# Turning the 32x32 corners on VectorE at level 32 of a triangular inversion

## The chip, the cores and the metric

The program runs on one core of one Trainium2 chip. The metric is the device time of one execution in microseconds (us). The kernel before took 787.18 us, the median of three runs (786.71 to 787.57). The profile is one further execution, whose own time was 788.39 us for a span of 786.7 us from the first to the last instruction. Engines are named as in the profile: PE is TensorE's matrix multiply, PEld its weight load, DVE is VectorE, ACT is ScalarE, POOL is GpSimd, SP is the engine that issues most DMAs.

## What is computed

The reference is one decoder layer on 256 tokens of width 1024 in float32. One input projection feeds three branches (causal attention with 8 heads of 64, an RWKV-7 mixer with 8 heads of 64, and a causal pooling mixer). Their gated sum is projected and added to x. Then a mixture of 32 experts follows (top 2 of 8 in one of 4 groups) and a final norm.

```python
def step(state, inp):                      # the RWKV-7 recurrence, per token
    r_t, w_t, k_t, v_t, a_t, b_t = inp
    sa = jnp.einsum('bhvk,bhk->bhv', state, a_t)
    state = (state * w_t[:, :, None, :] + sa[..., None] * b_t[:, :, None, :]
             + v_t[..., None] * k_t[:, :, None, :])
    return state, jnp.einsum('bhvk,bhk->bhv', state, r_t)
```

The kernel does this recurrence in two chunks of 128 tokens. Within a chunk the terms `sa` depend on each other through a strictly lower triangular 128x128 matrix A, so `sa` comes from a multiplication by (I - A)^-1. There are 16 such matrices (2 chunks x 8 heads), and it is their inversion that the change touches.

## The kernel before

All engines run their own instruction list and meet through semaphores. PE writes into eight PSUM banks. `FILLS` lists in order every use of a bank ("fill"); four banks serve the fills marked 0 and four those marked 1. PE counts `full` up when a fill is done, and the engine that empties a bank counts `drained` of that bank up. `wait_full` and `wait_drained` are waits on these.

The inversion works by doubling (L650 to L692 on PE). Each of the 16 matrices is split into two diagonal 64x64 halves, one on partitions 0 to 63 and one on partitions 64 to 127, and both are handled at once. `tri` holds the inverse of the diagonal blocks found so far and `triT` its transpose; they lie side by side as `tri_pair`. At level `size` of `LEVELS = (2, 4, 8, 16, 32)` the blocks of that size are joined in pairs: PE forms A x tri into the fill `A{size}_g` (L660), ACT copies that into `triA` (L1141), PE forms tri x triA into the fill `T{size}_g` (L671), and DVE copies the new corners under a mask into `tri` (L1488). The 16 matrices go in four groups `g` of four. For the next level the transpose must follow too: DVE transposes `tri` in blocks of 32x32 in place (`turn`, L1469, 128 partitions x 256 elements), which is all there is to it as long as a block is not larger than 32, since the transposed corner then lies in the same 32x32 block. PE waits for the semaphore `turned` before it uses `triT`.

Level 32 is handled in another way. Its new corner is a 32x32 block at rows 32 to 63 and columns 0 to 31 of each half, and its transpose belongs to rows 0 to 31 and columns 32 to 63, on another quarter of the partitions. So PE also computes the transposed product, triA x triT, into the other half of the bank (L674), and DVE copies both under one mask, 128x512 elements, into `tri_pair` (L1496).

Then PE joins the two 64x64 halves: `A64_g` (L684), which reads `tri` of the upper partitions, is copied by ACT (L1150), and `U_g` (L691), which reads `triT` of partitions 0 to 63, is copied by ACT into `invT` (L1155). POOL copies the two diagonal halves of `triT` into `invT` (L497) after it has waited for the drains of T32_0 to T32_3 and of two attention fills (L494); `invT` is first read by PE at L756, after 181 us. SP loads the piece gA0 after `U_3` (L362).

Behind the inversion DVE has the softmax of the attention: a reciprocal (L1500) and four multiplications of the probabilities (L1504, two of 128x512 and two of 128x1024 elements), of which the first two release PE's transposes `pT` of the heads 0 to 3 (L699) and the last two those of the heads 4 to 7. PE's own list has these right after `U_3`. Then come the products with V (L712, L715), the first product of the recurrence (L737), and the gate projections (L532). After the trunk the expert weights stream through four places of 4 MB; each transfer (L377) waits until a group of matmuls (L949 or L982) has freed its place.

Of the kernel before, what the change touches and what calls it, by code (L numbers as in the profile page):

```python
# [12 lines left out]
P = 128  # L13
# [46 lines left out]
LEVELS = (2, 4, 8, 16, 32)  # L60
# [39 lines left out]
def trunk_and_experts(nc, x, head, trunk, shared, exp_w1, exp_w3, exp_w2, final_norm_g, out):  # L100
    with ExitStack() as ctx:


        start = (nc.sbuf_base + 63) // 64 * 64
# [90 lines left out]
        tri_pair = blk(8, 2).rearrange("p (x n t) -> p x n t", x=2, n=16)  # L195
        tri, triT = tri_pair[:, 0], tri_pair[:, 1]
        triA = blk(12).rearrange("p (n t) -> p n t", n=16)
# [63 lines left out]
        s = {n: ctx.enter_context(nc.semaphore(n)) for n in SEMS}  # L261

        def bank(name):
            return ps[:, BANK[name], :]

        def wait_full(eng, *names):
            for name in names:
                eng.wait_ge(full, FULL[name])

        def wait_drained(eng, *names):  # L270
            for name in names:
                eng.wait_ge(drained[BANK[name]], USE[name] + 1)
# [163 lines left out]
        def _(g):  # L436
# [24 lines left out]
            for lev in range(6):  # L461
                b = 1 << lev
# [29 lines left out]
            nc.gpsimd.memset(invT[64:P, :, 0:64], 0.0).then_inc(s["corner_ok"], 1)  # L492
            g.wait_ge(s["corner_ok"], 1)
            wait_drained(g, "T32_0", "T32_1", "T32_2", "T32_3", "at4", "at5")  # L494
            for half in range(2):
                rows = slice(64 * half, 64 * half + 64)
                nc.gpsimd.tensor_copy(invT[rows, :, rows], triT[rows, :, :]).then_inc(s["diag_ok"], 1)  # L497
# [10 lines left out]
        def _(pe):  # L508
# [28 lines left out]
            b = open_fill("lora")  # L537
            for k in range(KD):
                need("raw_a" if k % 2 else "raw_v", k // 2 + 1)
                for i in range(2):  # L540
                    mm = pe.matmul(b[:, i * T:(i + 1) * T], head_w(k, i), h_raw[:, k, :],  # L541
                                   start=(k == i == 0), stop=(k == KD - 1), skip_group_check=True)
# [5 lines left out]
            b = open_fill("ssb")  # L548
# [9 lines left out]
            for i in range(2):  # L558
                u, b = open_fill(f"u{i}"), open_fill(f"a{i}")
                ends = {}  # L560
                for c in range(2):
# [3 lines left out]
                                          start=True, stop=True)  # L565
# [9 lines left out]
            for i in range(2):  # L575
                b = open_fill(f"ss{i}")
# [32 lines left out]
            for c in range(TT):  # L609
                b = open_fill(f"vn{c}")  # L610
                for t in range(CT):
                    mm = pe.transpose(b[:, t * P:(t + 1) * P], v_[:, t, c * P:(c + 1) * P], ident[:])
                close_fill(f"vn{c}", mm)
            for name, src, sem in (("bn", bt, "bt_ok"), ("kn", kt, "kt_ok")):
                need(sem, 1)
                b = open_fill(name)
                for t in range(CT):
                    mm = pe.transpose(b[:, t * P:(t + 1) * P], src[:, t, 0:P], ident[:])
                close_fill(name, mm)
            need("bonin_ok", 4)  # L620
            for i in range(2):
                b = open_fill(f"bon{i}")
# [10 lines left out]
            halves = (slice(0, 64), slice(64, P))  # L633

            for n in range(0, 16, 2):
# [6 lines left out]
                t, first = n // 8, n % 8  # L642
                w = need_piece("av")
                b = open_fill(f"av{t}") if first == 0 else bank(f"av{t}")
                for k in (first, first + 1):
                    mm = pe.matmul(b, hT[:, k, t * P:(t + 1) * P], w[:, k, :], start=(k == 0), stop=(k == KD - 1))  # L646
# [3 lines left out]
            for lev, size in enumerate(LEVELS):  # L650
                for g in range(4):
                    b = open_fill(f"A{size}_{g}")
                    if size == 2:
                        need("tri_ok", g + 1)
                    else:
                        wait_drained(pe, f"T{size // 2}_{g}")
                    for n in range(4 * g, 4 * g + 4):
                        i = n % 4
                        for rows in halves:
                            mm = pe.matmul(b[rows, i * 64:(i + 1) * 64], sc[rows, n, 0, rows], tri[rows, n, :],  # L660
                                           start=True, stop=True)
                    close_fill(f"A{size}_{g}", mm)
                for g in range(4):
                    b = open_fill(f"T{size}_{g}")
                    wait_drained(pe, f"A{size}_{g}")
                    if size > 2:
                        need("turned", 4 * (lev - 1) + g + 1)
                    for n in range(4 * g, 4 * g + 4):
                        i = n % 4
                        for rows in halves:  # L670
                            mm = pe.matmul(b[rows, i * 64:(i + 1) * 64], triT[rows, n, :], triA[rows, n, :],  # L671
                                           start=True, stop=True)
                        for rows in halves if size == 32 else ():
                            mm = pe.matmul(b[rows, 256 + i * 64:256 + (i + 1) * 64], triA[rows, n, :], triT[rows, n, :],  # L674
                                           start=True, stop=True)
                    close_fill(f"T{size}_{g}", mm)

            high, low = halves
            for g in range(4):
                b = open_fill(f"A64_{g}")  # L680
                wait_drained(pe, f"T32_{g}")
                for n in range(4 * g, 4 * g + 4):
                    i = n % 4
                    mm = pe.matmul(b[low, i * 64:(i + 1) * 64], sc[high, n, 0, low], tri[high, n, :], start=True, stop=True)  # L684
                close_fill(f"A64_{g}", mm)
            for g in range(4):
                b = open_fill(f"U_{g}")
                wait_drained(pe, f"A64_{g}")
                for n in range(4 * g, 4 * g + 4):
                    i = n % 4  # L690
                    mm = pe.matmul(b[high, i * 64:(i + 1) * 64], triA[low, n, :], triT[low, n, :], start=True, stop=True)  # L691
                close_fill(f"U_{g}", mm)  # L692


            def pT(h):
                b = open_fill(f"pt{h}")
# [38 lines left out]
            b = open_fill("X0")  # L735
            for h in range(H):
                mm = pe.matmul(heads_out(b, h), sc[:, h, 2, :], vn[:, 0, h * DH:(h + 1) * DH], start=True, stop=True)  # L737
# [16 lines left out]
            b = open_fill("SA0")  # L754
            for h in range(H):
                mm = pe.matmul(heads_out(b, h), invT[:, h, :], xs[0][:, h * DH:(h + 1) * DH], start=True, stop=True)  # L756
# [3 lines left out]
            for i, name in enumerate(("pw", "pw1")):  # L760
                b = open_fill(name)
                for c in range(2):
                    mm = pe.matmul(b[:, c * T:(c + 1) * T], poolw[:, 2 * i + c, :], pz[:, 2 * i + c, :],
                                   start=True, stop=True)
# [4 lines left out]
            b = open_fill("St")  # L769
# [22 lines left out]
            b = open_fill("SA1")  # L792
# [502 lines left out]
        def _(v):  # L1295
# [7 lines left out]
            def free(ins, name):  # L1303
                ins.then_inc(drained[BANK[name]], 1)

            def need(sem, n):
                v.wait_ge(s[sem], n)
# [156 lines left out]
            def masks(lev):  # L1464
                return level_mask[:, lev, :, :].bitcast(I32)

            def turn(out, first, g):

                return v.transpose(out[:, 4 * g:4 * g + 4, :].rearrange("p n t -> p (n t)"),  # L1469
                                   first[:, 4 * g:4 * g + 4, :].rearrange("p n t -> p (n t)"))  # L1470

            for n in range(16):
                wait_full(v, f"sc{n}")
                ins = v.tensor_tensor(sc[:, n, :, :].rearrange("p m t -> p (m t)"), bank(f"sc{n}"), flat_mask, ALU.mult)
                free(ins, f"sc{n}")
                if n % 4 == 3:
                    wait_drained(v, f"sc{n}")
                    for rows in (slice(0, 64), slice(64, P)):
                        v.copy_predicated(triT[rows, n - 3:n + 1, :], masks(0)[rows, 1].unsqueeze(1).to_broadcast([64, 4, 64]),
                                          sc[rows, n - 3:n + 1, 0, rows]).then_inc(s["triT_ok"], 1)  # L1480
                    need("triT_ok", n // 2 + 1)
                    turn(tri, triT, n // 4).then_inc(s["tri_ok"], 1)

            for lev, size in enumerate(LEVELS[:-1]):
                for g in range(4):
                    name = f"T{size}_{g}"
                    wait_full(v, name)
                    free(v.copy_predicated(tri[:, 4 * g:4 * g + 4, :], masks(lev + 1)[:, 0].unsqueeze(1).to_broadcast([P, 4, 64]),  # L1488
                                           bank(name)[:, 0:256].rearrange("p (n t) -> p n t", n=4)), name)
                for g in range(4):  # L1490
                    wait_drained(v, f"T{size}_{g}")
                    turn(triT, tri, g).then_inc(s["turned"], 1)
            for g in range(4):
                name = f"T32_{g}"
                wait_full(v, name)
                free(v.copy_predicated(tri_pair[:, :, 4 * g:4 * g + 4, :],  # L1496
                                       masks(len(LEVELS)).unsqueeze(2).to_broadcast([P, 2, 4, 64]),
                                       bank(name).rearrange("p (x n t) -> p x n t", x=2, n=4)), name)
            need("exp_ok", 1)
            link(v.reciprocal(asum[:], asum[:]))  # L1500
            for heads in (slice(0, 4), slice(4, H)):
# [308 lines left out]
```

## Time and profile before

| | |
|---|---|
| median of 3 runs | 787.18 us (786.71 to 787.57) |
| the profiled execution | 788.39 us, span 786.7 us |
| PE busy | 619.7 us (79%), 4263 matmul records |
| DVE busy | 178.7 us (23%), 375 instructions |
| ACT, POOL busy | 109.3 us (14%), 28.9 us (4%) |
| DMA | 245.80 MB, 312 GB/s over the span |
| the inversion's levels (L660 to L691) | 133.5 to 158.7 us |
| granted clock of PE, mean | 0.904 of full speed |

Busy time is the sum over an engine's instructions. A float32 matmul of the program shows as two matmul records, so a line that issues 32 matmuls has 64. "Idle before" is the time an engine stood before an instruction, with what released it. The chain of work that ended last is followed back from the last instruction, at each step to what released it.

### The profile page before, as it was taken

The numbers are of one execution on the slowest core, as the hardware profiler recorded it, in microseconds if no ns is written. First come the engines' busy times: TensorE is split into PE (matmuls) and PEld (weight loads), VectorE is DVE, ScalarE is ACT, GpSimd is POOL, SyncE is SP. The second block draws the span as 40 slices with busy tenths as digits, with TensorE's granted clock in tenths as the row PEclk, the third lists the DMA queues.
The fourth block names the chain that finished last, engine by engine and source line by source line (L and its number), as shares of the span: only waits on it lengthen the run. The fifth ranks groups of instructions, "written<-read, shape, count | busy, mean of one in ns | idle before, by whom it ended". The sixth has DMA issues, their size and how long they took to land.

```text
span 786.7 us, 9817 instructions
## 1 busy us (share of the span) xinstructions
PE 619.7 (79%) x4263; PEld 378.3 (48%) x4263; DVE 178.7 (23%) x375; ACT 109.3 (14%) x238; POOL 28.9 (4%) x79
## 2 busy tenths in 40 slices
PE   7999999999999999999937747646646656656655
PEld 6888865988888888474203213113113112122111
DVE  1548466760100353144101001001001001001001
ACT  2224041341011020132000000000000000000002
POOL 8200000020000000000000000000000000000000
PEclk9999999999999999999968978978978878878878
DMA  9824430042343269569999999999999999999995
GB/s 375 370 107 154 168 107 1 4 162 107 126 164 139 107 267 423 232 254 411 441 426 431 433 432 435 426 430 432 433 438 427 430 432 433 438 427 430 432 410 206
DMA packets 16529, 245.80 MB, mean 312 GB/s; under 512 B 1776, under 2 KB 1776, under 8 KB 7152
## 3 DMA queue, kind: packets, MB, share of 16 engines
q1 hardware_dynamic: 16320, 245.05, 74.8%
q8 instruction: 26, 0.43, 0.2%
q10 hardware_dynamic: 144, 0.26, 0.1%
q14 instruction: 7, 0.06, 0.0%
q0 software_dynamic: 32, 0.00, 0.0%
HBM read 244.26 MB, written 1.05 MB: 312 GB/s over the span
## 4 chain that ended last, share of the span: by engine, by line
PE 58%; DMA 35%; SPq 3%; DVE 2%; issue 1%; ACT 0%; POOLq 0%; DVEq 0%
DMA ring<-in_exp_w_dram 35%; PE ps L532 26%; PE ps L949 9%; PE ps L982 5%; PE ps L851 4%; SPq L425 2%; PE ps L646 2%; PE ps L541 1%; PE ps L671 1%; PE ps L660 1%; PE ps L630 1%; PE ps L963 1%; PE ps L930 1%; SPq L377 1%; DMA arena<-in_head_dram 0%
## 5 line engine op out<-in xcount | busy, mean ns | idle before, releaser
L949 PE MATMUL ps<-ring,xg 128*32 128x512 f32 x512 | 132.1, 705 | 58.0 <-DMA arena<-in_exp_w_dram 58.0
L532 PE MATMUL ps<-hT,ring 128*128 128x256 f32 x704 | 154.0, 380 | 0.1
L532 PEld LDWEIGHTS ps<-hT,ring 128*128 128x128 f32 x704 | 133.4, 190 | 19.7 <-issue 1.3
L949 PE MATMUL ps<-late,xg 128*32 128x512 f32 x224 | 62.2, 718 | 47.7 <-DMA ring<-in_exp_w_dram 47.7
L949 PEld LDWEIGHTS ps<-ring,xg 128*32 128x32 f32 x512 | 30.7, 127 | 110.1 <-DMA arena<-in_exp_w_dram 64.1
L982 PE MATMUL ps<-ring,hidT 128*32 128x512 f32 x192 | 57.2, 763 | 18.0 <-DMA arena<-in_exp_w_dram 18.0
L949 PE MATMUL ps<-arena,xg 128*32 128x512 f32 x224 | 62.9, 725 | 0.0
L1713 DVE TENSOR_TENSOR hid<-silu,ps 128x512 f32<-128x512 f32 x8 | 5.5, 688 | 251.6 <-PE ps L949 251.6
L949 PEld LDWEIGHTS ps<-late,xg 128*32 128x32 f32 x224 | 15.1, 129 | 93.4 <-issue 74.0
L982 PE MATMUL ps<-late,hidT 128*32 128x512 f32 x96 | 28.7, 765 | 18.0 <-DMA ring<-in_exp_w_dram 18.0
L982 PE MATMUL ps<-arena,hidT 128*32 128x512 f32 x152 | 35.5, 699 | 0.9 <-DVE hidT L1718 0.9
L982 PEld LDWEIGHTS ps<-ring,hidT 128*32 128x32 f32 x192 | 12.9, 136 | 37.4 <-issue 18.9
L1031 PE MATMUL ps<-y_rows,selT 128*128 128x512 f32 x56 | 25.9, 605 | 5.7 <-DVE y_rows L1721 5.7
L851 PE MATMUL ps<-ring,gm 128*128 128x512 f32 (+1 forms) x80 | 28.2, 508 | 0.0
L1227 ACT ACTIVATE xg<-ps,shared_sb 128x128 f32<-128x128 f32 x28 | 8.0, 368 | 137.5 <-PE ps L919 137.5
L1721 DVE COPY y_rows<-ps 128x512 f32<-128x512 f32 x7 | 4.8, 692 | 95.7 <-PE ps L982 95.7
L919 PE MATMUL ps<-selp,gm 128*128 128x128 f32 x224 | 26.2, 275 | 0.0
L919 PEld LDWEIGHTS ps<-selp,gm 128*128 128x128 f32 x224 | 25.6, 192 | 0.0
L982 PEld LDWEIGHTS ps<-late,hidT 128*32 128x32 f32 x96 | 7.4, 136 | 36.8 <-issue 36.8
L504 POOL TENSOR_SCALAR gm<-gm,final_rstd 128x512 f32<-128x512 f32 x1 | 1.6, 1582 | 609.0 <-DVE final_rstd L1742 609.0
L1250 ACT ACTIVATE silu<-ps 128x512 f32<-128x512 f32 x8 | 4.8, 595 | 121.1 <-PE ps L949 121.1
L1031 PEld LDWEIGHTS ps<-y_rows,selT 128*128 128x128 f32 x56 | 10.1, 189 | 22.1 <-DVE y_rows L1721 12.1
(337 smaller groups left out, 715.6 us busy)
## 6 DMA issues: line engine op xcount, KB each, us to landing
ring<-in_exp_w_dram SPq DMA_DIRECT2D x20, 4096.0 KB, 24.2
arena<-in_exp_w_dram SPq DMA_DIRECT2D x10, 4096.0 KB, 28.6
ring<-in_trunk_dram SPq DMA_DIRECT2D x18, 2048.0 KB, 8.5
late<-in_exp_w_dram SPq DMA_DIRECT2D x9, 4096.0 KB, 19.6
ring<-in_exp_w_dram SPq DMA_DIRECT2D x4, 2048.0 KB, 11.2
arena<-in_exp_w_dram SPq DMA_DIRECT2D x3, 2048.0 KB, 10.6
arena<-in_exp_w_dram SPq DMA_DIRECT2D x8, 512.0 KB, 10.9
late<-in_exp_w_dram SPq DMA_DIRECT2D x8, 512.0 KB, 6.6
```

The source lines that it names most:

```text
L377: sp.dma_start(place, expert_pair(m // 2, number)).then_inc(arrived, 16)
L425: sp.dma_start(last_rows(pairs)[:, half, k0 - 2:k1 - 2, e, :], expert_rows(2, last + e)[:, k0:k1, half * 512:(half + 1) * 512]).then_inc(l ...
L532: mm = pe.matmul(b[:, i * T:(i + 1) * T], w[:, k, (c0 + i) * P:(c0 + i + 1) * P], rhs[:, k, :], start=(k == 0), stop=(k == nk - 1))
L541: mm = pe.matmul(b[:, i * T:(i + 1) * T], head_w(k, i), h_raw[:, k, :], start=(k == i == 0), stop=(k == KD - 1), skip_group_check=True)
L630: return pe.matmul(bank(f"sc{n}")[:, m * T:(m + 1) * T], (bt, kt)[m][rows, h // 2, c * P:(c + 1) * P], ar[rows, h // 2, c, :, :].rearrange ...
L646: mm = pe.matmul(b, hT[:, k, t * P:(t + 1) * P], w[:, k, :], start=(k == 0), stop=(k == KD - 1))
L851: mm = pe.matmul(b[:, 0:cols], merged[:, k, t * P:(t + 1) * P], w[:, k, c0 % BW:c0 % BW + cols], start=(k == 0), stop=(k == KD - 1))
L919: mm = pe.matmul(ps[:, to, kk * P:(kk + 1) * P], xhat[:, t, k, :], selp[:, t, :, :].rearrange("p e c -> p (e c)"), start=(t == 0), stop=(t ...
L949: mm = pe.matmul(ps[strip(e), 4 + g, :], xg[b][:, k, strip(e)], w[:, k, :], start=(k == 0), stop=(k == KD - 1))
L982: mm = pe.matmul(ps[strip(e), 5 + n, :], hidT[:, k, strip(e)], w, start=(k == 0), stop=(k == HC - 1))
L1031: pe.matmul(ps[:, 2 * t + half, :], selT[b][:, t * P:(t + 1) * P], y_rows[:, half * 512:(half + 1) * 512], start=False, stop=False, skip_g ...
L1227: ins = a.activation(xg[b][:, k, :], ps[:, source, k * P:(k + 1) * P], ACT.Copy, scale=g2_rows[:, k:k + 1])
```

## The change

At level 32 PE computes only the fill's first half: the transposed products of L674 are gone. DVE's loop over the levels now covers all five: the masked copy of level 32 is the same 128x256 copy into `tri` as in the other levels. In place of `turn`, the new `turn_corner(g)` issues two transposes on DVE, each of 32 partitions x 4 matrices x 32 columns: the corners on partitions 32 to 63 go to partitions 0 to 31 of `triT`, and those on 96 to 127 to 64 to 95. They come after all four masked copies. PE's `U_g` waits for the turns of its group (`turned` at 16 + 2g + 2), and POOL waits for all eight (`turned` at 24) ahead of its copies of `triT`. The loops over `A64_g` and `U_g` are written as functions and called in the same order.

```diff
             wait_drained(g, "T32_0", "T32_1", "T32_2", "T32_3", "at4", "at5")
+            g.wait_ge(s["turned"], 24)
             for half in range(2):
...
-                        for rows in halves if size == 32 else ():
-                            mm = pe.matmul(b[rows, 256 + i * 64:256 + (i + 1) * 64], triA[rows, n, :], triT[rows, n, :],
-                                           start=True, stop=True)
                     close_fill(f"T{size}_{g}", mm)
...
                 b = open_fill(f"U_{g}")
                 wait_drained(pe, f"A64_{g}")
+                need("turned", 16 + 2 * g + 2)
                 for n in range(4 * g, 4 * g + 4):
...
+            def turn_corner(g):
+
+                for first in (0, 64):
+                    v.transpose(triT[first:first + 32, 4 * g:4 * g + 4, 32:64],
+                                tri[first + 32:first + 64, 4 * g:4 * g + 4, 0:32]).then_inc(s["turned"], 1)
+
...
-            for lev, size in enumerate(LEVELS[:-1]):
+            for lev, size in enumerate(LEVELS):
                 for g in range(4):
                     name = f"T{size}_{g}"
                     wait_full(v, name)
...
                 for g in range(4):
                     wait_drained(v, f"T{size}_{g}")
-                    turn(triT, tri, g).then_inc(s["turned"], 1)
-            for g in range(4):
-                name = f"T32_{g}"
-                wait_full(v, name)
-                free(v.copy_predicated(tri_pair[:, :, 4 * g:4 * g + 4, :],
-                                       masks(len(LEVELS)).unsqueeze(2).to_broadcast([P, 2, 4, 64]),
-                                       bank(name).rearrange("p (x n t) -> p x n t", x=2, n=4)), name)
+                    if size < 32:
+                        turn(triT, tri, g).then_inc(s["turned"], 1)
+                    else:
+                        turn_corner(g)
             need("exp_ok", 1)
```

## Rows read from the trace of the kernel before

**Rows 1.** The page, part 4: chain that ended last, share by engine
```profile
PE 58%; DMA 35%; SPq 3%; DVE 2%; issue 1%; ACT 0%; POOLq 0%; DVEq 0%
```

**Rows 2.** Chain in order of time: start us, duration us, engine and line
```profile
147.03 1.63 PE ps L671 x56
...
149.19 1.87 PE ps L660 x64
...
152.62 0.23 issue
...
155.32 0.73 DVE arena L1496
...
156.82 2.07 DVE gm L1504
...
159.03 1.50 PE ps L699 x12
...
161.60 0.85 PE ps L699 x6
...
386.55 7.05 PE ps L949 x64
...
394.20 31.05 DMA ring<-in_exp_w_dram
...
464.26 9.22 PE ps L949 x64
```

**Rows 3.** PE: line L674 (ns min/median/max, first and last start); timeline of L691
```profile
L674 PE MATMUL ps<-arena x64: 218/218/267, 151.0 to 155.1; 64*64 64x64 f32 x64
...
156.81 1.85 PE L691 MATMUL ps<-arena 64*64 64x64 f32 x29
```

**Rows 4.** DVE, four lines: ns min/median/max, first and last start us, forms
```profile
L1421 DVE SCALAR_TENSOR_TENSOR gm<-ps,dist x8: 281/281/292, 105.8 to 107.2; 128x128 f32<-128x128 f32 x8
...
L1418 DVE SCALAR_TENSOR_TENSOR gm<-ps,dist x8: 415/416/425, 96.7 to 99.0; 128x256 f32<-128x256 f32 x8
...
L1479 DVE COPY_PREDICATED arena<-level_mask,arena x8: 435/442/449, 115.1 to 133.4; 64x256 f32<-64x256 int32 x8
...
L1469 DVE STREAM_TRANSPOSE arena<-arena x20: 401/404/445, 116.0 to 150.6; 128x256 f32<-128x256 f32 x20
```

**Rows 5.** Timeline of DVE: start us, us, line, operation, out<-in, count [idle before]
```profile
127.02 0.91 DVE L1479 COPY_PREDICATED arena<-level_mask,arena 64x256 f32<-64x256 int32 x2
...
137.80 1.42 DVE L1469 STREAM_TRANSPOSE arena<-arena 128x256 f32<-128x256 f32 x4
...
149.23 0.45 DVE L1488 COPY_PREDICATED arena<-level_mask,ps 128x256 f32<-128x256 int32 x1 [0.33 <-PE ps L671]
...
155.94 0.23 DVE L1500 RECIPROCAL asum<-asum 128x16 f32<-128x16 f32 x1
...
158.80 1.52 DVE L1504 TENSOR_TENSOR gm<-gm,asum 128x512 f32<-128x512 f32 x1
...
160.25 1.21 DVE L1504 TENSOR_TENSOR gm<-gm,asum 128x1024 f32<-128x1024 f32 x1
```

**Rows 6.** Timeline of POOL, and the DVE work POOL waits for last
```profile
156.39 3.38 POOL L497 COPY arena<-arena 64x1024 f32<-64x1024 f32 x2 [72.36 <-DVE arena L1496]
...
780.32 0.16 DVE L1742 RECIPROCAL final_rstd<-small 128x1 f32<-128x1 f32 x1 [0.47 <-ACT small L1240]
...
780.67 1.58 POOL L504 TENSOR_SCALAR gm<-gm,final_rstd 128x512 f32<-128x512 f32 x1 [608.99 <-DVE final_rstd L1742]
```

**Rows 7.** Last matmuls before a stop; stretches with PEclk third from last
```profile
745.31 0.60 PE L949 MATMUL ps<-ring,xg 128*32 128x512 f32 x2
...
452.85 0.60 PE L949 MATMUL ps<-arena,xg 128*32 128x512 f32 x2
...
748.00:749.00 1.00, 0.00 (x0) 0.00 (x0) 0.00 (x0) 0.00 (x0) 0.00 (x0) 0.73 1.22 524
457.40:458.40 1.00, 0.00 (x0) 0.00 (x0) 0.00 (x0) 0.00 (x0) 0.00 (x0) 0.96 0.99 426
```

More of the change, by code:

```diff
@@ L672, in _, with last_A @@
                                            start=True, stop=True)
-                        for rows in halves if size == 32 else ():
-                            mm = pe.matmul(b[rows, 256 + i * 64:256 + (i + 1) * 64], triA[rows, n, :], triT[rows, n, :],
-                                           start=True, stop=True)
                     close_fill(f"T{size}_{g}", mm)
             high, low = halves
-            for g in range(4):
+            def last_A(g):
                 b = open_fill(f"A64_{g}")
@@ L685, in _, with last_U @@
                 close_fill(f"A64_{g}", mm)
-            for g in range(4):
+            def last_U(g):
                 b = open_fill(f"U_{g}")
                 wait_drained(pe, f"A64_{g}")
+                need("turned", 16 + 2 * g + 2)
                 for n in range(4 * g, 4 * g + 4):
@@ L692, in _ @@
                 close_fill(f"U_{g}", mm)
+            for g in range(4):
+                last_A(g)
+            for g in range(4):
+                last_U(g)
             def pT(h):
@@ L1491, in _ @@
                     wait_drained(v, f"T{size}_{g}")
-                    turn(triT, tri, g).then_inc(s["turned"], 1)
-            for g in range(4):
-                name = f"T32_{g}"
-                wait_full(v, name)
-                free(v.copy_predicated(tri_pair[:, :, 4 * g:4 * g + 4, :],
-                                       masks(len(LEVELS)).unsqueeze(2).to_broadcast([P, 2, 4, 64]),
-                                       bank(name).rearrange("p (x n t) -> p x n t", x=2, n=4)), name)
+                    if size < 32:
+                        turn(triT, tri, g).then_inc(s["turned"], 1)
+                    else:
+                        turn_corner(g)
             need("exp_ok", 1)
```

## The prediction

> **What bounds the kernel now.** I read the page's chain first. It gives TensorE 58% of the span and the DMA of expert weights 35% [rows 1]. The chain in order of time then shows two regimes [rows 2]. Up to 393.8 us it lies almost wholly on PE. From 394.20 it is a loop in which a 4 MB transfer of some 29 to 31 us is issued when a group of matmuls ends, and the next group waits for it. The change sits in the first regime, in the last levels of the inversion (150.9 to 161.6 us). Every transfer of the loop is released by a matmul that comes later, so I take it that a shift of the chain at 161.6 reaches the end whole, whichever its sign.
>
> In that stretch the chain leaves PE once. VectorE's last masked copy starts at 155.32, then come the reciprocal and the softmax scaling of L1504, and PE's transposes of the probabilities (L699, called pT here) start at 159.03 [rows 2]. PE had ended its own work at 156.81 + 1.85 = 158.66 [rows 3]. So DVE binds by 0.37 us and PE is close behind: work taken from PE alone is worth nothing here, and the question is when DVE starts L1500.
>
> **What goes.** PE loses the 64 records of L674 [rows 3]. A level of 64 records takes 1.87 us on the chain (A32 from 149.19 on) [rows 2], so about 1.9 us. DVE's copies of level 32 shrink from 512 to 256 elements, 0.73 to 0.446 us [rows 2, 5], and each starts earlier, because its matmuls are half as many.
>
> **Where the last copy then stands.** T32 starts at 149.19 + 1.87 = 151.06. A level without a stall takes 1.87, but T16 took 149.19 - 147.03 = 2.16: after 56 of its 64 records PE stood for 0.3 us, and in T32 it stands again at 152.62 [rows 2], by the timeline after 53 records. From the one stall to the other are 8 + 64 + 53 = 125 matmul records. That reads as a stall by place in the instruction stream, and I expect it at the same place again, now inside the last group of the halved T32. So T32 ends at 151.06 + 2.16 = 153.22 and the last copy runs, as that of T16 does [rows 5], 0.04 us behind: 153.26 to 153.71. Were the stall gone, all would be 0.29 earlier.
>
> **What is added: eight turns on DVE.** Each takes 32 partitions x 128 elements. No such row exists, so I bound it. Four whole turns (256 elements) take 1.42 us with 0.404 each, so one starts every 0.339 us, ahead of the end of the last [rows 4, 5]. 128 elements less are worth 415 - 281 = 0.134 us [rows 4]. Low end: 0.339 - 0.134 = 0.205 from start to start. But these turns differ in one thing. They alternate between partitions 32 to 63 into 0 to 31 and 96 to 127 into 64 to 95. The only pair in the trace that changes its first partition is L1479 (rows 0 to 63, then 64 to 127, no wait between): 0.91 us for two of 0.442, so the second starts 0.47 later, about 0.036 after the first has ended, with no overlap [rows 4, 5]. A turn that stands alone takes 0.445 in place of 0.404 [rows 4]. Taken value: 0.445 - 0.134 = 0.311 long, 0.347 from start to start. High end, if half the elements cost as much as all: 0.481. The taken value is from the row nearest in kind.
>
> The Trainium skill, VectorE: DVE Perf Modes, section Two Vector instructions with no wait between them, says that a Vector instruction whose input or output begins in another group of 32 partitions than the last one's is held until all earlier ones have finished. The pair of L1479 agrees. By that rule all eight turns and the reciprocal behind them are held.
>
> **The sum on DVE.** Copy ends 153.71, first turn at 153.74, last turn ends at 153.74 + 7 x 0.347 + 0.311 = 156.48; in the kernel before the work ended at 155.32 + 0.73 = 156.05. There the reciprocal started 0.11 ahead of that end (155.94 [rows 5]); behind a turn of other partitions it starts 0.04 after it, 0.15 more. So DVE's scaling stands at +0.43 + 0.15 = +0.58 us: the turns eat the whole gain.
>
> **PE.** From T32's end to the end of U was 158.66 - 155.32 = 3.34 us, so U would end at 156.6. Its new wait for the turns of its own group (behind it stands all of PE) is met for groups 0 to 2. U_3 must wait for the last turn at 156.48 and then takes some 0.5: PE is free at 157.0, 1.7 us earlier than before, and waits for DVE. The gA0 load that waits for U_3 leaves earlier too; its piece is used some 50 us later.
>
> **POOL.** The added wait on POOL stands ahead of its two copies of L497; what is behind it (the load and broadcast of the final weights, and PE's SA0 after 180 us) has more than 15 us to spare. The copies themselves matter. They and L1504 take turns: an L1504 of 1024 elements takes 1.21 us when POOL is quiet (160.25), and 2.07 at 156.82, where a copy runs; the 512 of 158.80 take 1.52 [rows 2, 5]. Before, POOL's first copy started at 156.39, 0.34 after DVE's end and 0.18 after the first L1504, so one POOL copy fell ahead of the second L1504, which pT waits for. Now the order can flip. POOL's last wait was followed by two more waits in its code (L494); the new one on the turns is the last. In the one place where POOL waits last for DVE it starts 0.19 after it (780.48 to 780.67) [rows 6]. L1504 starts at 0.04 + 0.23 + 0.04 = 0.31 after the last turn. So I expect POOL ahead: both its copies (0.88 each: 156.39 + 3.38 less the end of the L1504 at 158.89) run before the second L1504 ends. That ends at 156.48 + 0.19 + 0.88 + 0.61 + 0.88 + 1.21 = 160.25, and pT starts 0.14 later, at 160.4 in place of 159.03: +1.37. The fourth L1504 ends no later for the flip, and the next transposes (161.60) had a slack of 0.07 behind PE's own work [rows 2]. So +1.3.
>
> The Trainium skill, SBUF — State Buffer, section Who interferes with whom, says that a Vector instruction with two SBUF inputs and a GpSimd one that reads SBUF block each other whole, and that order of issue decides who blocks. The rows of L1504 agree in size. By the rule the order alone is worth one POOL copy.
>
> **Forecast.** The profiled run took 788.39 for a span of 786.7; its successor would be 789.7. Against the median of 787.18: **788.5 us**, +1.3. A measurement of this kernel can tell about 0.2% (1.6 us; the three runs span 0.9), so this is no change, on the slow side.
>
> **Rivals.**
> - Clock. PE now idles from 157.0 to 160.4, 3.4 us. Its granted clock was 1.00 (2.4 GHz) all through this stretch. In the expert loop it falls to 1.2 GHz some time after PE stops: in the shortest of the twelve stops I read at 748.46, 2.55 us after PE's last matmul ended at 745.91, in the longest at 458.3, 4.9 us after 453.45; four of the twelve came within 3.4 us [rows 7]. It decides from an idle of about 2.6 us. Price: a group of 64 matmuls takes 9.22 instead of 7.05 when it starts at the lower clock [rows 2], so 2.2 us: 790.7, slower. For it: the idle is new. Against: eight of twelve stops outlasted 3.4 us.
> - Order kept. L1504 gets in ahead of POOL as before. Then only DVE's +0.58 less the 0.07 of slack: 787.7. PE idles 2.6 us, at the very edge. For it: the margin is only 0.12 us and hangs on one row of POOL.
> - Turns overlap. Start to start 0.205, no hold: first turn at 153.60, end at 153.60 + 7 x 0.205 + 0.27 = 155.3, 0.75 ahead of before: 786.4 (786.1 without PE's stall). For it: whole turns do overlap. Against: L1479.
> - Turns cost as much as whole ones, 0.481 apart: DVE at +1.65, 788.8, or 789.6 with POOL ahead.
>
> **Chances.** POOL ahead, clock kept (forecast): 0.32. POOL ahead, clock falls: 0.16 (four of twelve of that case). Order kept: 0.26. Turns overlap: 0.15. Turns at full price: 0.06. Others 0.05. The range reaches from the overlapping turns less the spread of a run, 786.0, to the full-price turns, 789.6, and leaves out the fallen clock (0.16) and little below. Slower by over 0.2% (above 788.75): the fallen clock, most of the full price, and nearly a third of the forecast, in which the spread carries it over: 0.32. Faster by over 0.2% (below 785.6): 0.04. The rest, 0.64, is the same.
>
> **What would show it.** L674 gone, and PE idle of 2.5 to 3.5 us before L699. The last 256-element masked copy at about 153.3. Eight turns, each some 0.31 long and 0.35 apart (0.2 apart: the third rival; 0.48: the fourth). POOL's first copy before or after the first L1504, and that L1504 at 0.7 or about 1.5 us long. The granted clock at 1.00 from 157 to 168, or 0.50. The loop after 394 shifted as a whole. I am wrong if the shift at 161.6 doesn't reach 394, or if the stall of PE wanders.

## The result and the profile after

The changed kernel takes 790.0 us (median of 7, 789.57 to 790.9) where the kernel before takes 787.18 (7 runs, 786.27 to 787.57): ratio 1.0041, 95% interval 1.0031 to 1.0051. It is slower by 2.8 us, and the interval of the ratio leaves out 1. The time lies outside the range of 786.0 to 789.6 and on the other side of 0.2% than forecast. The profiled run took 789.9 us for a span of 788.2.

One point of the text on the kernel before was told the wrong way round: `A64_g` reads `tri` of partitions 0 to 63, and `U_g` reads `triT` of partitions 64 to 127. So PE's new wait is for the second turn of each group; the counts and times of the prediction don't depend on it.

The chain in order of time of the changed kernel (start us, duration us, engine and line; L661 and L672 are the levels' matmuls, L1480 the new turns, L1512 the scaling, L704 is pT, L742 the product behind the attention):

```profile
132.64 2.01 PE ps L661 x64
...
145.85 1.87 PE ps L672 x64
147.72 1.87 PE ps L661 x64
...
154.31 0.30 DVE arena L1480
154.61 0.03 issue
154.64 0.27 DVE asum L1508
...
156.29 2.06 DVE gm L1512
...
158.49 2.79 PE ps L704 x12
...
166.90 1.93 PE ps L742 x16
...
395.43 31.13 DMA ring<-in_exp_w_dram
```

The timeline of the same stretch on PE, DVE and POOL:

```profile
158.49 2.79 PE L704 MATMUL ps<-ident,gm 128*128 128x128 f32 x12 [3.08 <-DVE gm L1512]
...
151.97 2.64 DVE L1480 STREAM_TRANSPOSE arena<-arena 32x128 f32<-32x128 f32 x8
154.64 0.25 DVE L1508 RECIPROCAL asum<-asum 128x16 f32<-128x16 f32 x1
154.93 1.43 DVE L1512 TENSOR_TENSOR gm<-gm,asum 128x512 f32<-128x512 f32 x1
...
154.78 2.48 POOL L498 COPY arena<-arena 64x1024 f32<-64x1024 f32 x2 [71.64 <-DVE arena L1480]
```

And stretches of 1 us, with PE's busy time second and its granted clock third from last:

```profile
155.00:156.00 1.00, 0.40 (x7) 0.27 (x5) 1.00 (x1) 0.53 (x2) 0.94 (x2) 1.00 0.00 0
156.00:157.00 1.00, 0.00 (x0) 0.00 (x0) 1.00 (x2) 0.00 (x0) 1.00 (x1) 0.57 1.46 270
157.00:158.00 1.00, 0.00 (x0) 0.00 (x0) 1.00 (x1) 0.00 (x0) 0.69 (x2) 0.50 0.40 131
162.00:163.00 1.00, 1.00 (x10) 0.67 (x7) 0.93 (x4) 0.00 (x0) 0.00 (x0) 0.51 0.86 346
163.00:164.00 1.00, 1.00 (x14) 0.83 (x14) 0.90 (x6) 0.61 (x2) 0.00 (x0) 1.00 1.04 426
```

The two profiles are compared best from the start of T32, since they differ ahead of it for reasons that aren't the change's (this one is 0.90 us ahead when the inversion begins, and PE's stalls in T8 and T16 are absent; over all the profiles below, with the change and without it, the inversion begins between 132.0 and 133.5 us). T32 starts at 147.72 + 1.87 = 149.59, in the kernel before at 151.06. To pT it is 158.49 - 149.59 = 8.90 us, before 7.97 [rows 2]: **+0.93**. From pT to the product behind the attention it is 166.90 - 158.49 = 8.41 us, and 165.66 - 159.03 = 6.63 before: **+1.78**. Together +2.7, close to the difference of the medians (2.8). The same twelve records of pT take 2.79 us in place of 1.50 [rows 2]. The reason stands in the stretches: PE ends U at 155.41 and idles 3.08 us; the clock falls in the stretch with a mean of 0.57, that is at 156.14, and is back at 163.0. The loop's first transfer on the chain starts at 395.43, 1.23 us later than before [rows 2], as L742 does (166.90 against 165.66): what the trunk loses, the loop keeps. It is 1.2 and not 2.7 in this pair of profiles because this one was 1.47 us ahead at T32's start.

### The profile page after: what moved, and what is told of

The parts are those of the page before. It is cut to its first block, busy times and chain, and to the rows that moved or that the text cites. A ratio compares the mean times of both kernels' runs of the same rounds, so it can differ in the third digit from the quotient of the medians.

```text
span 788.2 us, 9698 instructions
## 1 busy us (share of the span) xinstructions
PE 619.5 (79%) x4199; PEld 377.8 (48%) x4199; DVE 180.7 (23%) x383; ACT 109.7 (14%) x238; POOL 29.9 (4%) x79
## 4 chain that ended last, share of the span: by engine, by line
PE 58%; DMA 35%; SPq 3%; DVE 2%; issue 1%; ACT 0%; POOLq 0%; DVEq 0%
DMA ring<-in_exp_w_dram 35%; PE ps L533 26%; PE ps L954 9%; PE ps L987 5%; PE ps L856 4%; SPq L425 2%; PE ps L647 2%; PE ps L661 1%; PE ps L542 1%; PE ps L672 1%; PE ps L631 1%; PE ps L968 1%; PE ps L704 1%; PE ps L935 1%; SPq L377 1%
```

## The experiments

I name a run by its label. The measured times are gathered in a table at the end of this part.

**Is it the clock?** e3_filler gives PE something to do in the gap:

```diff
             for g in range(4):
                 last_U(g)
+            filler = open_fill("pt0")
+            for _ in range(3):
+                pe.matmul(filler, ident[:], causal[:, :, :].rearrange("p m t -> p (m t)"), start=True, stop=True)
```

> The changed kernel with three more 128x512 matmuls on PE between U_3 and the first pT, into the bank that pT overwrites. They fill some 2.6 us of the 3.08 us in which PE idled. If the fallen clock is what the 1.8 us are (from the first pT to L742: 8.41 us in place of 6.63), the clock stays at 1.00, that stretch is back at 6.6 and the time is 790.0 - 1.8 = 788.2. If that stretch is long for another reason (ACT's copies, DVE, DMA), it stays at 8.4 and the time at 790.0, or above by what the filler pushes back.

The clock stays, and pT takes its old time. Timeline and stretches of e3_filler:

```profile
158.79 1.50 PE L707 MATMUL ps<-ident,gm 128*128 128x128 f32 x12 [0.31 <-DVE gm L1515]
...
156.00:158.00 2.00, 2.00 (x6) 0.76 (x4) 2.00 (x2) 0.12 (x1) 1.63 (x3) 1.00 0.81 160
158.00:160.00 2.00, 1.69 (x13) 1.25 (x12) 2.00 (x3) 0.66 (x2) 0.70 (x1) 1.00 0.92 385
```

The median is 788.55, 1.45 below the changed kernel, the ratio to the kernel before 1.0018 (1.0009 to 1.0026) in place of 1.0041, and the stretch from pT on is back at 6.53 us. Nothing but PE's idleness was changed, so the fallen clock is shown to be about half of the loss. The rest is that pT still starts later than before: 9.14 us after T32's start in place of 7.97.

**Does an idle do it without the change?** e6_before_delay3 and e6_before_delay1 leave the kernel before as it is and only make DVE late (delay1 has `range(1)`):

```diff
             need("exp_ok", 1)
+            for _ in range(3):
+                link(v.memset(blk(13), 0.0))
             link(v.reciprocal(asum[:], asum[:]))
```

> The kernel before with three idle fills of 128x1024 on DVE ahead of L1500 (1.1 us each), so that PE idles some 3 us ahead of pT, as in the changed kernel, but with its own U, which waits for nothing. POOL's copies are over by then, so pT is 2.6 us later, not 3.4. If an idle of 3 us is enough to drop the clock: 787.2 + 2.6 + 1.8 = 791.6, and PEclk of 0.50 around pT. If it takes the changed kernel's U with its waits as well: 789.8 with the clock at 1.00.

> The kernel before with one idle fill on DVE: pT some 1.1 us later, PE idle 1.4 us behind its own U. If the clock can fall at so short an idle behind the matmuls of A64 and U, the runs spread from 788.2 to 790.0. If it takes an idle of 2.5 us or more, as in the expert loop: all near 788.2.

Stretches of e6_before_delay3 (PE stops at 157.08), then of e6_before_delay1 (PE stops at 157.80 and resumes at 159.39):

```profile
157.00:158.00 1.00, 0.08 (x2) 0.00 (x0) 0.97 (x2) 0.40 (x2) 0.75 (x1) 1.00 0.00 0
158.00:159.00 1.00, 0.00 (x0) 0.00 (x0) 0.96 (x3) 0.00 (x0) 0.08 (x1) 0.65 1.44 279
```

```profile
159.00:160.00 1.00, 0.61 (x6) 0.64 (x7) 1.00 (x3) 0.05 (x1) 0.31 (x1) 1.00 0.65 147
160.00:161.00 1.00, 1.00 (x9) 0.96 (x6) 1.00 (x2) 1.00 (x3) 0.00 (x0) 0.64 0.78 328
```

With three fills the clock falls 1.2 us after the stop, and all five times (790.8 to 791.8) are those forecast for the fallen clock. So the waits inside the changed kernel's U aren't needed for it. With one fill, an idle of 1.59 us, the clock falls too, 2.5 us after the stop, when PE is already at work on pT; the eight times run from 788.5 to 790.2. The expectation that 2.5 us of idle are needed is refuted.

**Does it matter what PE did ahead of the idle?** e10_dense_then_idle has e3's three matmuls behind U in the kernel before, and five of the fills, so that an idle of 2.7 us follows dense matmuls. It was measured twice.

> The kernel before with three 128x512 matmuls (2.6 us) behind U_3 and five idle fills on DVE ahead of L1500, so that PE idles some 2.9 us as with three fills alone, but behind dense matmuls and not behind the 64x64 ones of U. If only the length of the idle counts, the clock falls as there, 1 to 2 us after PE stops, and the stretch from pT to L737 takes 8.4 us: 787.1 + 5.0 + 1.8 = 793.9. If it counts what ran ahead of the idle, the fall comes 2.5 us or more after the stop as in the expert loop, mostly too late: stretch 6.6 us, 792.1.

> The same kernel once more (dense matmuls, then 2.9 us of idle), for a second look at its clock and five more times. If dense work ahead of the idle keeps the clock: 1.00 around pT and times near 792.4, a part of them at most near 794.2. If the first look was chance and the idle alone decides as behind U, where all five times were those of a fallen clock: 0.50 around pT, and most times near 794.2.

The first profile, with PE idle from 160.47 to 163.20, shows no fall:

```profile
161.00:163.00 2.00, 0.00 (x0) 0.00 (x0) 1.97 (x4) 0.00 (x0) 0.00 (x0) 1.00 1.07 452
163.00:164.00 1.00, 0.80 (x8) 0.83 (x9) 1.00 (x3) 0.25 (x1) 0.00 (x0) 1.00 0.89 378
```

The second, with PE stopped at 159.82, shows one at 162.58, 2.8 us after the stop:

```profile
160.00:162.00 2.00, 0.00 (x0) 0.00 (x0) 1.93 (x4) 0.00 (x0) 0.00 (x0) 1.00 0.99 418
162.00:163.00 1.00, 0.45 (x3) 0.48 (x4) 1.00 (x3) 0.00 (x0) 0.00 (x0) 0.79 1.09 462
```

2.8 us is within what the expert loop shows: 2.6 to 4.9 us in the twelve stops of the prediction, and down to 2.0 us in the profiles of the experiments (e1_pool_late: stop at 455.70, fall at 457.75). Behind the 64x64 matmuls of A64 and U seven profiles have 0.6, 0.7, 1.2, 1.4, 2.5, 3.7 and 3.7 us. The four shortest are all behind the small matmuls and below all of the loop's, so what PE did ahead of the idle may well matter. But e10 has one fall in two profiles, and its times (792.7 to 795.1, then 792.7 to 793.7) lie between the two forecasts: that dense work keeps the clock isn't shown.

In four of the seven (e2_low_first, e8_two_turns, e4_no_turns and e6_before_delay1) the clock fell only after PE had resumed, in the midst of pT, and in e10_again as pT began. No run puts other matmuls in the place of pT's transposes, so what they did to the clock stays open.

**POOL.** e1_pool_late adds one wait to the changed kernel, e5_before_pool_late the same to the kernel before:

```diff
             g.wait_ge(s["turned"], 24)
+            g.wait_ge(s["prob_ok"], 4)
             for half in range(2):
```

> The changed kernel with POOL's two copies of L497 held back until all four L1504 are done. If POOL's copies got ahead of both L1504 that pT waits for (1.36 us for the first with its wait, 2.06 for the second, in place of 0.61 and 1.21), pT starts 1.6 us earlier. PE then idles 1.5 us in place of 3.1. With the clock kept: 790.0 - 1.6 - 1.8 = 786.6. With the clock fallen all the same: 788.4. If POOL costs nothing: 790.0.

> The kernel before with POOL's two copies held back until all four L1504 are done. The second L1504 no longer waits 0.85 us for POOL, but PE is busy with U until 0.37 us before pT, so pT gains 0.3 only: 786.7. If POOL's copy costs the whole 0.85: 786.2. If nothing: 787.1.

The four scalings take 3.56 us in e1 in place of 5.14, and PE's idle is down to 1.50 us. From T32's start to pT it is 7.82 us in place of 8.90: 1.1 earlier and not 1.6, because PE's stall cost 0.5 us inside T32 in this profile. The clock fell all the same, 0.6 us after PE's stop, the shortest of all. The twelve times run from 786.2 to 790.2: the low ones are near the forecast for a kept clock (786.6), the high ones above that for a fallen one (788.4). The profiled execution is one of the high ones (790.08), and from pT on it takes 9.04 us: the fall cost 2.4 us there. In the kernel before the same wait takes 0.64 us off the way to pT, where 0.3 was forecast; the other 0.3 is PE's shorter stall in T32. The time isn't told from no change (ratio 0.9994, 0.9985 to 1.0003).

**The turns.** e2_low_first orders them by partitions, all four of 96 to 127 first (PE's wait follows, `16 + g + 1`):

```diff
-                    else:
-                        turn_corner(g)
+            for first in (64, 0):
+                for g in range(4):
+                    turn_corner(g, first)
```

> The changed kernel with the eight turns in another order: the four from partitions 96 to 127 first, then the four from 32 to 63, so that the first partition changes twice and not eight times. If a turn is held because it changes partitions, they follow each other every 0.2 us and not every 0.334, and end 0.75 us earlier: pT at -0.75. PE idles 2.4 to 2.9 us: 789.2 with the fallen clock, 787.5 if it holds. If turns cost 0.334 in any order: 790.0.

In the chain of e2_low_first:

```profile
152.80 0.89 DVE arena L1478 x4
153.69 0.03 issue
153.72 0.88 DVE arena L1478 x4
```

Four turns take 0.89 us with the last one's 0.26 to 0.27: 0.205 from start to start. Between the two fours, where the partitions change, there is no overlap. In the changed kernel each turn starts 0.03 after the end of the last, every 0.334 us. That is the hold named in the prediction, shown with its price of 0.13 us a turn, 0.84 for the eight. The median is 789.35: the clock falls (3.7 us after the stop).

e4_no_turns takes the turns and the waits on them away:

```diff
-            g.wait_ge(s["turned"], 24)
...
-                need("turned", 16 + 2 * g + 2)
...
-                    else:
-                        turn_corner(g)
```

> The changed kernel without its eight turns and the two waits on them: the transposed corners of level 32 are not formed, and all that reads them computes with zeros in their place. DVE starts L1508 2.8 us earlier, POOL's first copy falls behind the first L1512 again, pT starts 3.5 us earlier right behind U, and the clock holds: 790.0 - 3.5 - 1.8 = 784.7. If PE's removed matmuls were worth nothing and the turns cost nothing: 790.

From T32's start to pT it is 6.63 us, 1.34 less than in the kernel before: so much PE's and DVE's shorter level 32 brings. It is 2.27 less than with the turns, not 3.5, since POOL still gets ahead of the first scaling (153.94 against 154.12). And in the profile the clock falls, at an idle of 1.16 us and 0.2 after PE had resumed. The median is 786.76 (785.5 to 788.6), with a ratio of 0.9991 (0.9981 to 1.0002): even free turns would hardly have made this change pay, with POOL ahead and the clock falling as here.

**Two turns in place of eight.** Two turns of 32x512 do the work of the eight. e8_two_turns has them alone, e7_two_turns_pool_late with POOL's copies held back, and e11_best_filler is e7 with one matmul of e3's kind. The waits on `turned` are set to match.

```diff
+            def turn_corners(first):
+                v.transpose(triT[first:first + 32, :, 32:64], tri[first + 32:first + 64, :, 0:32]).then_inc(s["turned"], 1)
...
+            for first in (64, 0):
+                turn_corners(first)
```

> The changed kernel with two turns of 32x512 in place of eight of 32x128, and POOL not held back. Turns of 1.44 us in place of 2.64: pT 1.2 us earlier, still behind both POOL copies, PE idle about 2.3 us. With the fallen clock 788.8, with the kept one 787.0. If POOL falls behind the first L1512: 0.8 less.

> The changed kernel with two turns of 32x512 in place of eight of 32x128, those of partitions 96 to 127 first, and POOL's copies held back behind L1512. Two turns of about 0.7 us take 1.45 in place of 2.64, and POOL's two copies no longer stand ahead of pT (1.6 us). pT starts 2.8 us earlier, PE idles some 0.9 us and the clock holds: 790.0 - 2.8 - 1.8 = 785.4, 0.2% faster than the kernel before. If a large turn costs 2.6 us for two: 786.6. If the clock falls all the same: 787.2.

> The version with two turns and POOL held back, with one more 128x512 matmul (0.87 us) on PE between U_3 and the first pT, where PE idles 0.83 us. If the clock falls there in a part of the executions (which would explain its runs from 785.4 to 789.0), the filler takes the slow ones away: all runs near 785.6 to 786.3, median 785.9, 0.15% faster than the kernel before. If the spread has another cause, it stays and the median with it at 787.2.

The two turns take 1.44 us together, 0.70 each (e7_two_turns_pool_late, line L1479; ns min/median/max, first and last start):

```profile
L1479 DVE STREAM_TRANSPOSE arena<-arena x2: 699/702/705, 153.6 to 154.4; 32x512 f32<-32x512 f32 x2
```

e8 comes to 788.89 as forecast for a fallen clock. e7 was forecast at 785.4; it keeps its clock in the profile, but its times spread from 785.4 to 789.0 with the median at 787.18. With the one matmul more, e11 runs from 785.48 to 786.79, 786.15 in the median: 0.9990 of the kernel before (0.9981 to 0.9999), barely clear of no change, and 3.9 us below the changed kernel.

That the filler did this by holding the clock isn't shown. The one profile of e7 has the time of its median, 787.18, with the clock at 1.00 around pT. It lies 1.7 above e7's fastest, and PE's stalls in T8, T16 and T32 add up to some 1.6 us in it. In its chain T16 takes 148.79 - 146.08 = 2.71 us in place of 1.87:

```profile
146.08 1.63 PE ps L673 x56
147.72 0.62 issue
148.34 0.45 PE ps L673 x8
148.79 1.87 PE ps L662 x64
```

e7 was also measured beside a kernel before that itself ran from 786.2 to 789.4, e11 beside one that ran from 786.3 to 787.7, and the intervals of their ratios overlap (e7: 0.9986 to 1.0006).

| run | T32 to pT | pT to next product | PE idle | fall after PE's stop | median | ratio to before |
|---|---|---|---|---|---|---|
| before | 7.97 | 6.63 | 0.37 | none | 787.18 | 1 |
| changed | 8.90 | 8.41 | 3.08 | 0.7 | 790.0 | 1.0041 |
| e3_filler | 9.14 | 6.53 | 0.31 | none | 788.55 | 1.0018 |
| e1_pool_late | 7.82 | 9.04 | 1.50 | 0.6 | 788.55 | 1.0011 |
| e2_low_first | 8.39 | 7.90 | 2.92 | 3.7 | 789.35 | 1.0028 |
| e8_two_turns | 7.79 | 7.89 | 2.41 | 3.7 | 788.89 | 1.0027 |
| e7_two_turns_pool_late | 6.72 | 6.53 | 0.83 | none | 787.18 | 0.9996 |
| e11_best_filler | 6.67 | 6.34 | none | none | 786.15 | 0.9990 |
| e4_no_turns | 6.63 | 7.94 | 1.16 | 1.4 | 786.76 | 0.9991 |
| e5_before_pool_late | 7.33 | 6.49 | none | none | 786.63 | 0.9994 |
| e6_before_delay1 | 8.69 | 7.89 | 1.59 | 2.5 | 789.51 | 1.0031 |
| e6_before_delay3 | 10.45 | 8.62 | 3.12 | 1.2 | 791.44 | 1.0050 |
| e10_dense_then_idle | 13.11 | 6.69 | 2.73 | none | 793.74 | 1.0087 |
| e10_again | 12.83 | 7.93 | 2.73 | 2.8 | 793.28 | 1.0079 |

All but the ratio in us. The first four columns of numbers are from one profile each, the median from 5 to 12 runs. The experiments were measured in three sets, in which the median of the kernel before lay between 786.87 and 787.48. Each ratio is an estimate over all runs of its own set, so it can differ a little from the quotient of two medians.

## Why the prediction was wrong

**The step that failed** is the choice between the forecast and its first rival: that PE's clock outlasts the new idle. I read the point from which it decides off the expert loop, 2.6 us at the shortest, and gave the fall one chance in three for an idle of 3.4 us. Here it fell 0.7 us after PE's stop, and with other runs at idles of 1.2 to 1.6 us. Nor does the length of the idle decide alone: with 2.92 us (e2) and 2.41 us (e8) the clock outlasted the idle and fell in pT, which costs too: the stretch behind takes 7.9 us in place of 6.6. The stops of the loop follow 7 to 9 us of dense matmuls of 512 columns. The idle here follows the 64x64 matmuls of the inversion, in the last 4 us (A64 and U) at about half the levels' rate. I took the row that was at hand for the one that is nearest in kind; that this difference is what brought the fall forward agrees with the four shortest falls, but isn't shown. The rival's own sum, 790.7, was near the result, partly by luck: it has +1.3 ahead of pT, which measured 0.93, and 2.2 for the clock, which measured 1.78. The range left this rival out.

**Place of the gain and of the bound: right.** PE gave up L674, and the turns and POOL's copies eat more than the 1.34 us that the shorter level 32 brings without turns (e4); DVE is what pT waits for.

**The turns: right.** 0.302 long and 0.334 apart, against 0.311 and 0.347, and held by the change of partitions, which e2 shows.

**PE's new wait: wrong, and without weight.** I took it for met for groups 0 to 2. In the changed kernel U_1, U_2 and U_3 each stand some 0.2 us for their turns, and from T32's end to U's end it takes 3.95 us in place of 3.34. PE is free 5.82 us after T32's start, where I had 157.0 - 151.06 = 5.94, and it is DVE that pT waits for.

**PE's stall: the place right, the length wrong.** Wherever a profile has it, with the change or without, it stands behind record 60 of T8, 56 of T16 and 52 or 53 of T32, so it is tied to a place in the instruction stream. But its length changes from execution to execution: nothing at all three places in the changed kernel's profile and e8's, 0.84 us in T16 of e7_two_turns_pool_late. I took over the length of one execution. That took 0.3 off the way to pT.

**POOL ahead: right.** POOL starts 0.17 us after the last turn ends, and the first scaling 0.15 after POOL. The first L1512 takes 1.43 us in place of 0.6 to 0.7, the second 2.06. From the first one's start to the second one's end it is 158.35 - 154.93 = 3.42 us, and 2.68 before. The price of the flip is 0.74. My sum has 160.25 - 156.79 = 3.46 us for this stretch, so 0.78.

**The sum to pT:** +0.93 measured for +1.37. The stall gave 0.30 of the difference, the turns 0.10 and the two scalings 0.04. **The shift to the end: right.** It reaches the loop whole (1.24 at L742, 1.23 at the first transfer).

## What to carry to other kernels

Work taken from an engine that isn't last to finish buys idle time, and on TensorE idle time can be dearer than the work: look at what the engine does on both sides of the new gap, and price the clock for the stage behind it. A filler of about the length of the gap is a cheap test, and in the changed kernel it gave back 1.45 us. On VectorE sort small transposes by the partitions that they begin at, or merge them: eight turns took 2.64 us in alternation, 1.80 sorted and 1.44 as two. And a wait added to a third engine moves the moment at which it comes in; ask whose instructions its own will then take turns with.

## What the runs showed of the hardware

- The granted clock fell from 2.4 to 1.2 GHz as early as 0.6 us after PE's last matmul (e1_pool_late), behind 64x64 matmuls, and in four profiles (e2, e8, e4, e6_before_delay1) only when PE had already resumed with its transposes.
- The same program can keep and lose it from one execution to the next: the kernel of e10 has 1.00 throughout pT in one profile and 0.50 in the other, with an idle of 2.73 us in both. The spreads of e1_pool_late (4.0 us) and e7_two_turns_pool_late (3.5 us) may hold both cases, which one profile of each can't show.
- A VectorE transpose that begins at other partitions than the last starts 0.03 us after the end of that one; with the same partitions it starts 0.06 us ahead of it (0.205 against 0.334 from start to start at 128 elements).
- PE's stall in a stream of small matmuls stands at the same records in every profile that has it, some 125 records apart, and lasts from nothing to 0.84 us.
